# 64-slot expert jobs: halves turned by transposes and summed by VectorE, output halves folded in one step

**Profile.** How to read it: one execution, slowest core, us unless ns; L and a number is a source line. 1 busy time by engine, 2 the same in 40 slices (tenths; PEclk the granted TensorE clock), 3 DMA queues, 4 the chain that set the end, 5 groups by cost and what they waited for, 6 DMA issues and landing times.

```text
span 1690.6 us, 27185 instructions
## 1 busy us (share of the span) xinstructions
PE 1528.4 (90%) x10366; PEld 1106.2 (65%) x10366; DVE 823.5 (49%) x1399; ACT 638.8 (38%) x1002; POOL 154.9 (9%) x237
## 2 busy tenths in 40 slices
PE   5889999998787999989987699999999998989994
PEld 2667777776675888779975487448834784434783
DVE  3436666667516545442204497029802891000895
ACT  1222222222114444423322386138712782111784
POOL 0033333334000000001100100000000000000001
PEclk9889999999898999989996799999999999999997
DMA  9631111104857552643237499999999998999982
GB/s 398 260 159 47 45 47 47 47 3 159 271 235 313 198 194 80 250 201 140 104 126 323 169 380 358 420 421 421 390 385 421 422 381 344 422 421 421 421 344 87
DMA packets 63347, 434.29 MB, mean 257 GB/s; under 512 B 6912, under 2 KB 8064, under 8 KB 16256
## 3 DMA queue, kind: packets, MB, share of 16 engines
q1 hardware_dynamic: 54432, 403.20, 59.4%
q0 software_dynamic: 7216, 26.74, 4.5%
q10 hardware_dynamic: 1584, 2.73, 0.4%
HBM read 411.15 MB, written 21.50 MB: 256 GB/s over the span
## 4 chain that ended last, share of the span: by engine, by line
PE 73%; DVE 10%; issue 7%; DMA 6%; ACT 2%; POOL 1%; DVEq 0%; POOLq 0%; ACTq 0%; SPq 0%
PE PS L942 20%; PE PS L972 11%; PE PS L1019 7%; PE PS L692 5%; PE PS L1089 4%; PE PS L669 3%; PE PS L1037 3%; DMA MIX<-w_mod 2%; PE PS L1026 2%; PE PS L1094 2%; PE PS L649 2%; PE PS L775 1%; PE PS L633 1%; DVE MIX L1869 1%; PE PS L755 1%
## 5 line engine op out<-in xcount | busy, mean ns | idle before, releaser
L1727 DVE TENSOR_TENSOR LO<-W,HI 128x1024 fp32r<-128x1024 f32 x332 | 394.4, 1222 | 94.1 <-ACT HI L1212 71.9
L1212 ACT ACTIVATE HI<-W 128x1024 fp32r<-128x1024 f32 x332 | 345.1, 1059 | 84.7 <-PE PS L942 45.1
L942 PE MATMUL PS<-HI,XHI 128*128 128x512 f32 x528 | 214.6, 406 | 21.4 <-ACT XHI L1410 11.2
L942 PE MATMUL PS<-HI,XLO 128*128 128x512 f32 x528 | 208.8, 395 | 0.0
L1019 PE MATMUL PS<-W 128*64 128x512 f32 x704 | 172.8, 614 | 2.3 <-issue 2.3
L942 PE MATMUL PS<-LO,XHI 128*128 128x512 f32 x528 | 157.6, 393 | 0.4 <-DVE LO L1727 0.3
L2175 DVE TENSOR_TENSOR W<-W,PS 128x128 f32<-128x128 f32 x44 | 12.7, 288 | 295.2 <-ACT W L1521 295.2
L942 PEld LDWEIGHTS PS<-HI,XHI 128*128 128x128 f32 x528 | 100.8, 191 | 45.6 <-issue 14.5
L942 PEld LDWEIGHTS PS<-LO,XHI 128*128 128x128 f32 x528 | 99.4, 189 | 24.3 <-DVE LO L1727 2.8
L942 PEld LDWEIGHTS PS<-HI,XLO 128*128 128x128 f32 x528 | 100.9, 191 | 19.5
L1019 PEld LDWEIGHTS PS<-W 128*64 128x64 f32 x704 | 48.1, 139 | 84.4 <-issue 81.7
(11 more groups left out here) (327 smaller groups left out, 2263.0 us busy)
## 6 DMA issues: line engine op xcount, KB each, us to landing
W<-w_exp SPq DMA_DIRECT2D x265, 1024.0 KB, 11.8
W<-w_ffn SPq DMA_DIRECT2D x33, 1024.0 KB, 4.8
MIX<-w_mod SPq DMA_DIRECT2D x28, 1024.0 KB, 12.5
W<-w_mod SPq DMA_DIRECT2D x20, 1024.0 KB, 11.8
W<-w_rkv SPq DMA_DIRECT2D x8, 1792.0 KB, 7.4
W<-w_qkv SPq DMA_DIRECT2D x8, 1536.0 KB, 8.0
x_rows<-ZERO POOLq DMA_DIRECT2D x1, 6656.0 KB, 26.2
y_rows<-ZERO POOLq DMA_DIRECT2D x1, 6656.0 KB, 44.1
```

The source lines that it names most:

```text
L942: last = mm(PS[2 * (s % 2) + g], x[:, 2 * n + k, T * g:T * g + T], w[:, 512 * k:512 * k + 512], start=(n == 0 and k == 0 and i == 0 and le ...
L1212: fn(HI[:, u % NBUF], raw_unit(phase, u), ACT.Copy).then_inc(hi_ready, 1)
L1727: tt(LO[:, u % NBUF], raw_unit(phase, u), HI[:, u % NBUF].bitcast(F32), ALU.subtract)\
```

**Starting point.**

- time, median of 3: 1696.04 us (1688.21 to 1697.29)
- profiled execution: 1692.2 us, span in the trace 1690.6 us
- TensorE busy (matmul): 1528.4 us, 90% of the span
- VectorE, ScalarE busy: 823.5 us (49%), 638.8 us (38%)
- chain of waits: TensorE's share: 73% of the span
- mean granted clock of TensorE: 0.945 of full speed
- gate and up matmuls of light jobs (L1019): 704 records, 172.8 us
- down matmuls of light jobs (L1037): 352 records, 83.7 us
- the weight queue: 403.20 MB, 59.4% of the DMA engines' span

**Task.**

```python
def swiglu(x, wg, wu, wd):
    return (jax.nn.silu(x @ wg) * (x @ wu)) @ wd

def top2_moe_swiglu(x, router_w, router_b, exp_wg, exp_wu, exp_wd):   # D_MODEL = 1024, D_FF_EXPERT = 2816
    ...
    top_p, top_i = lax.top_k(probs, TOP_K)
    ...
    for e in range(N_EXPERTS):
        out = out + combine[:, e:e + 1] * swiglu(xt, exp_wg[e], exp_wu[e], exp_wd[e])
```

**Change tried.** In a light job, `fold` now makes four plain 128x128 transposes of `EV` into a whole bank, and VectorE adds the two halves with one `reduce_sum` from PSUM to a new SBUF tile `GU`. SiLU and the product read `GU` instead of PSUM. At the end of a light job ahead of a heavy one, ScalarE makes the heavy job's first two splits ahead of the copies to `YB` instead of behind them. The two output halves are folded after both copies, side by side on 128 partitions of one bank; one copy of 128x512 brings them to `YF`, which now is `EV[0]`, and two stores of 64x512 replace one of 64x1024. `stored` counts the stores accordingly.

```diff
--- before.py
+++ after.py
@@ -296,11 +296,13 @@
         R8 = {n: scratch(2, NE) for n in ("key", "rank", "less", "base", "shift")}
         R64 = [scratch(2, NE * NE).rearrange("p (a b) -> p a b", a=NE) for _ in range(2)]
         EV = [x.rearrange("p g f -> p (g f)") for x in (SG, HM)]
-        YF = extra[0:FEW, 0:D]
+        YF = EV[0]
         few = RING * LOAD + D
         XF = W[:, few:few + C * FEW].rearrange("p (c t) -> p c t", c=C)
         SL, HF = (W[:, few + C * FEW + 4 * FEW * n:few + C * FEW + 4 * FEW * (n + 1)]
                   .rearrange("p (n f t) -> p n f t", n=2, f=2) for n in range(2))
+        few += C * FEW + 8 * FEW
+        GU = W[:, few:few + 8 * FEW].rearrange("p (n f t) -> p n f t", n=2, f=4)
         JOBI = sb("JOBI", NJ + 1, I32)
         ROWI = sb("ROWI", 2 * G, I32).rearrange("p (g k) -> p g k", g=G)
         SHARE = sb("SHARE", 2 * G).rearrange("p (g k) -> p g k", g=G)
@@ -363,8 +365,12 @@
                                         [sem(f"pick_full{i}") for i in range(2 * G)])
         pick_act, pick_dve = sem("pick_act"), sem("pick_dve")
         raw_used, xf_ready, ev_ready = sem("raw_used"), sem("xf_ready"), sem("ev_ready")
-        fold_psum, sl_ready, hf_ready = sem("fold_psum"), sem("sl_ready"), sem("hf_ready")
-        yb_ready, yfold_psum, yf_ready = sem("yb_ready"), sem("yfold_psum"), sem("yf_ready")
+        fold_psum, gu_ready, sl_ready, hf_ready = sem("fold_psum"), sem("gu_ready"), sem("sl_ready"), sem("hf_ready")
+        yfold_psum, yf_ready = sem("yfold_psum"), sem("yf_ready")
+
+        def stored(h, l):
+
+            return 16 * h + 32 * l + 32
         y_out = sem("y_out")
         dve_order, act_order, pool_order = sem("dve_order"), sem("act_order"), sem("pool_order")
 
@@ -1023,8 +1029,8 @@
                 def fold(s):
                     pe.wait_ge(ev_ready, NS * l + s + 1)
                     for i in range(4):
-                        last = mm(PS[1 + 2 * (s % 2)][:, FEW * i:FEW * i + FEW], EV[s % 2][:, P * i:P * i + P], EYE,
-                                  start=True, stop=True)
+                        last = nc.tensor.transpose(PS[1 + 2 * (s % 2)][:, P * i:P * i + P],
+                                                   EV[s % 2][:, P * i:P * i + P], IDENT)
                     last.then_inc(fold_psum, 1)
 
                 def few_down(s):
@@ -1050,10 +1056,11 @@
                 turn_tokens(j + 1)
                 fold(NS - 1)
                 few_down(NS - 1)
-                pe.wait_ge(yb_ready, l + 1)
-                mm(PS[1][0:FEW], EYE, YB[:, 0:512], start=True, stop=True)
                 pe.wait_ge(down_free, j + 2)
-                mm(PS[3][0:FEW], EYE, YB[:, 512:D], start=True, stop=True).then_inc(yfold_psum, 1)
+                for half in range(2):
+                    last = mm(PS[1][FEW * half:FEW * half + FEW], EYE, YB[:, 512 * half:512 * half + 512],
+                              start=True, stop=True)
+                last.then_inc(yfold_psum, 1)
 
             pe.wait_ge(mod_ready, 3)
             swiglu("ffn", 0, 0, G)
@@ -1370,7 +1377,7 @@
             rows(1, 0, EARLY)
             norm(3, XT)
 
-            def swiglu(phase, base, h, groups, j=0):
+            def swiglu(phase, base, h, groups, j=0, l=0):
                 width = T * groups
 
                 def gate(s):
@@ -1378,7 +1385,7 @@
                     if not (phase == "ffn" and s == 0):
                         act.wait_ge(hm_ready, base + s)
                     if phase == "exp" and s == 0:
-                        act.wait_ge(y_free, 16 * j + 32)
+                        act.wait_ge(y_free, stored(h, l))
                     for g in range(groups):
                         last = fn(SG[:, g], PS[2 * (s % 2) + g][:, 0:FB], ACT.Silu)
                     last.then_inc(sg_ready, 1)
@@ -1494,9 +1501,9 @@
                     last = fn(XF[:, 4 * b:4 * b + 4], PS[6 + b].rearrange("p (c s) -> p c s", c=4)[:, :, 0:FEW], ACT.Copy)
                 last.then_inc(xf_ready, 1)
 
-            def heavy(h, j, then_light):
+            def heavy(h, j, l, then_light):
                 fn(WARM[:, 1:2], WARM[:, 0:1], ACT.Silu)
-                swiglu("exp", NS * h + NS, h, 1, j)
+                swiglu("exp", NS * h + NS, h, 1, j, l)
                 if then_light:
                     tokens_few(j + 1)
                 else:
@@ -1508,18 +1515,17 @@
                     last = fn(YB[:, 512 * half:512 * half + 512], PS[4 + half], ACT.Copy)
                 last.then_inc(down_free, 1)
 
-            def light(l, j, then_heavy):
+            def light(l, j, h, then_heavy):
                 fn(WARM[:, 1:2], WARM[:, 0:1], ACT.Silu)
-                act.wait_ge(y_free, 16 * j + 32)
+                act.wait_ge(y_free, stored(h, l))
 
                 def evict(s):
                     act.wait_ge(raw_used, FFN_LOADS * l + gu_unit(s, 3) // 2 + 1)
                     fn(EV[s % 2], PS[2 * (s % 2)], ACT.Copy).then_inc(ev_ready, 1)
 
                 def gate(s):
-                    act.wait_ge(fold_psum, NS * l + s + 1)
-                    fn(SL[:, s % 2], PS[1 + 2 * (s % 2)][:, 0:2 * FEW].rearrange("p (f t) -> p f t", f=2), ACT.Silu)\
-                        .then_inc(sl_ready, 1)
+                    act.wait_ge(gu_ready, NS * l + s + 1)
+                    fn(SL[:, s % 2], GU[:, s % 2, 0:2], ACT.Silu).then_inc(sl_ready, 1)
 
                 for s in range(NS):
                     if s:
@@ -1530,30 +1536,28 @@
                     tokens_few(j + 1)
                 else:
                     tokens_high(j + 1)
-                act.wait_ge(raw_used, FFN_LOADS * (l + 1))
-                fn(YB[:, 0:512], PS[4], ACT.Copy).then_inc(yb_ready, 1)
-                fn(YB[:, 512:D], PS[5], ACT.Copy).then_inc(down_free, 1)
-                if then_heavy is not None:
                     for u in range(AHEAD):
                         split("exp", u, then_heavy, j + 1)
+                act.wait_ge(raw_used, FFN_LOADS * (l + 1))
+                for half in range(2):
+                    last = fn(YB[:, 512 * half:512 * half + 512], PS[4 + half], ACT.Copy)
+                last.then_inc(down_free, 1)
                 act.wait_ge(yfold_psum, l + 1)
-                for half in range(2):
-                    last = fn(YF[:, 512 * half:512 * half + 512], PS[1 + 2 * half][0:FEW], ACT.Copy)
-                last.then_inc(yf_ready, 1)
+                fn(YF, PS[1], ACT.Copy).then_inc(yf_ready, 1)
 
             for u in range(AHEAD):
                 split("exp", u)
             act.wait_ge(jobs_ready, 1)
             heavies = act.value_load(JOBI[0:1, NJ:NJ + 1], min_val=NHEAVY, max_val=NHEAVY + NOVER)
             tokens_high(0)
-            heavy(0, 0, True)
+            heavy(0, 0, 0, True)
             with act.Fori(0, 2) as i:
-                light(i, 2 * i + 1, i + 1)
-                heavy(i + 1, 2 * i + 2, True)
-            light(2, 5, None)
-            light(3, 6, NHEAVY - 1)
+                light(i, 2 * i + 1, i + 1, i + 1)
+                heavy(i + 1, 2 * i + 2, i + 1, True)
+            light(2, 5, 3, None)
+            light(3, 6, 3, NHEAVY - 1)
             with act.Fori(NHEAVY - 1, heavies) as h:
-                heavy(h, h + NLIGHT, False)
+                heavy(h, h + NLIGHT, NLIGHT, False)
             for g in range(G):
                 act.wait_ge(pick_full[2 * g], 16)
                 fn(PICK[g][:, 0], PICK[g][:, 0], ACT.Copy, scale=SHARE[:, g, 0:1]).then_inc(pick_act, 1)
@@ -1665,8 +1669,9 @@
                 src = x_jobs[j] if isinstance(j, int) else x_jobs[bass.ds(j, 1)].rearrange("a s d -> (a s) d")
                 pool.dma_start(XN, src).then_inc(xn_full, 16)
 
-            def rows_of(j, n):
-                return y_rows[SLOTS * j:SLOTS * j + n] if isinstance(j, int) else y_rows[bass.ds(SLOTS * j, n)]
+            def rows_of(j, n, cols=slice(0, D)):
+                return y_rows[SLOTS * j:SLOTS * j + n, cols] if isinstance(j, int) else \
+                    y_rows[bass.ds(SLOTS * j, n), cols]
 
             def heavy(j):
                 pool.wait_ge(xt_psum, j + 1)
@@ -1678,7 +1683,9 @@
                 pool.wait_ge(xt_psum, j + 1)
                 tokens_in(j + 1)
                 pool.wait_ge(yf_ready, l + 1)
-                pool.dma_start(rows_of(j, FEW), YF).then_inc(y_free, 16)
+                for half in range(2):
+                    pool.dma_start(rows_of(j, FEW, slice(512 * half, 512 * half + 512)),
+                                   YF[FEW * half:FEW * half + FEW]).then_inc(y_free, 16)
 
             pool.wait_ge(y_free, 32)
             pool.wait_ge(hn_sbuf, 4)
@@ -1699,7 +1706,7 @@
             light(3, 6)
             with pool.Fori(NHEAVY - 1, heavies) as h:
                 heavy(h + NLIGHT)
-            pool.wait_ge(y_free, 16 * heavies + 16 * (NLIGHT + 2))
+            pool.wait_ge(y_free, stored(heavies, NLIGHT))
             tt(ZERO[:, 0:1], ZERO[:, 0:1], ZERO[:, 0:1], ALU.add).then_inc(zero_ready, 1)
             pool.wait_ge(zero_ready, 2)
```

(6 more changed lines are left out.)

**Predicted.** TensorE was taken to bound the light jobs, with weight loading as second limit; 26 us saved, less 4 (chain), 4 (job ends) and 5 (weight waits), gave 13 us: 1683 us predicted, between 1673 and 1692.

**After the run.** The kernel now needs 0.64% less time.

The changed kernel takes 1686.89 us (median of 20 executions, 1680.72 to 1695.68) against 1696.37 us before (median of 20). The ratio is 0.9936, with a 95% interval of 0.9918 to 0.9955: 0.6% less, or about 10.9 us by the ratio (9.5 us by the medians).

The account below looks back on a forecast made before the run.

Parts of the forecast that it names:

- the fold: In light slices, four transposes take 0.43 us where TensorE was held 1.04: 0.6 us less in 44 slices, 26 us.
- the longer chain: In light slices, VectorE's sum (0.7 us), SiLU and product take about 1.6 us, nearly hidden: 0.1 us a slice, 4 us lost.
- the job ends: At four light job ends, the exposed sum and splits ahead of the eviction lose about 1 us each, 4 us.
- the weight queue: In two light jobs in a row, weight loads limit the 11 us saving to about 6; 5 us go to waits.
- The way to the other side: VectorE's sum over 1 us and later stores stall each slice and make following jobs wait: 1699 us; no chance given.
- the ring of loads: Buffered weight loads, drained in light jobs and refilled in heavy ones; about three loads there when the second light job ended.

Follow-up runs that it names:

- second trace: The changed kernel run once more without alteration, beside the kernel without waits for stores: 1684.92 us, ratio 0.9929 to the kernel before.

**Why the prediction was right, and where its terms were off.**

The prediction was 1683 us, 13 us below the kernel before. The measured gain is 10.9 us (ratio 0.9936, 0.9918 to 0.9955), at 1686.89 us. The main cause stands as forecast: four transposes hold TensorE for 0.58 us where four f32 matmuls held it for 1.04, VectorE adds the halves beside it, and TensorE bounds a light slice as long as weights are there, so that the slice went from 6.34 to 5.89 us. That the sum of the terms came so near is in part luck: the fold was put too high by some 8 us, the longer chain and the job ends too high as losses by 7 us, and the weight queue too low by 3 us.

- **The fold.** Forecast were 0.43 us instead of 1.04, 0.6 us less in each of 44 slices, 26 us. Measured were 0.58 us (start of the transposes to start of the next matmuls), and the slice went from 6.34 to 5.89 us: 0.45 us, or 18 us over the 40 intervals between folds; what the four last folds save is in the job ends below. This is the mis-sized term. The 0.43 came from the weight loads of eight transposes in a row (0.86 us); four transposes have 0.42 us of weight loads too, but the next matmuls start 0.16 us behind them. With the transposes and the sum alone the slice took the same 5.89 us, and the kernel 1689.4 us beside 1700.45 of the kernel before on the same chip (ratio 0.9920, 0.9882 to 0.9958). The Trainium skill, "TensorE: Matmul & The Clock Gate", under Terms, says that the transpose mode is four times as fast for FP32. The trace agrees in direction: 0.42 us of weight loads for four 128-column transposes, 0.97 us for four 64-column f32 matmuls with two records each.
- **The longer chain behind the fold.** Forecast were 0.7 us for the sum, and 4 us lost in all. The sum took 0.69 us, and nothing was lost: it, SiLU (0.31 us) and the product (0.29 us) end 1.47 us after the transposes, and the down matmuls start 1.77 us after them, as before. The way to the other side that the prediction named, a sum of over 1 us that stalls every slice and two stores that land later, did not come: the two stores of a light job had both landed 6.6 to 7.1 us after the first of them was issued, and the one store before took 6.3 to 6.8 us.
- **The job ends.** Forecast was 1 us at each of four, from the exposed sum and from splits ahead of the eviction. From the last fold to the heavy job's first matmul it went from 6.3 to 6.6 us, and with the new job end alone it was 6.2 us. So the splits cost nothing; the exposed sum (0.69 us), less what the shorter fold gives, would account for the 0.3 us. With the new job end alone the kernel took 1695.72 us beside 1700.45 (ratio 0.9969, 0.9941 to 0.9997), so it may bring some microseconds, which the forecast had as a loss. It isn't the main cause: with the transposes and the sum but the old job end the ratio was 0.9920.
- **The weight queue.** Forecast was that the ring of loads runs dry at the end of the two light jobs in a row, and 5 us go back. Measured were 8.0 us: five slices of 6.86 to 7.45 us instead of 5.89 (7.2 us), and 0.8 us in the last one. Three loads of 1 MB in 7.45 us are 422 GB/s (3 x 1.0486 MB / 7.45 us), the 420 to 422 GB/s at which the queue ran there. The kernel before had no such wait. The Trainium skill, "DMA: Bandwidth & Descriptors", "Where 436 GB/s comes from", puts the ceiling of the fabric at 435 GB/s, and the trace is just under it. The same section says that for transfers between HBM and SBUF a lower limit of about 358 GB/s binds; the 420 to 422 GB/s of these loads, with one core at work, are above that, and the measurement decides.
- **The sum.** By the traces it is 0.45 us times 40 intervals between folds (18 us), less 0.3 us at three job ends ahead of a heavy job (0.9 us) and 8.0 us of weight waits: 9.1 us. The two traces are 9.9 us apart from the first light job to the end of the last heavy one, the measured times 10.9 us. But this sum leaves out the stores, and between these two traces they cancel almost by chance: at the start of the first light job the changed kernel lost 5.1 us more to the heavy job's store, in the two light jobs in a row it lost 4.3 us less, and the rest of the stretch was 1.5 us shorter. A part of those 4.3 us is the granted clock. TensorE idled about as long in both kernels ahead of the second of these jobs, 3.06 us in the changed one and 3.25 us before; behind it the first slice took 5.89 us at a granted clock of 1.00 in the one, and 8.01 us instead of 6.34 in the other, where from 1496 to 1498 us the clock was 0.50.

That the queue takes weight time back, and that it is not only the job ends or the stores that do, was tested from two sides. With light jobs that loaded half of each tile (which leaves out half of the weights, so that the result is not the reference's), every slice of the changed kernel took 5.89 us, and the changed kernel was 13.3 us below the kernel before with the same half loads (15 us by the ratios, 16.3 us in the traces). With the waits for stores taken away, which by an estimate from the trace cost about 23 us with the lower clock behind them, only 13 to 14 us came back, and weight waits filled the second light job in a row, where nine slices took 6.45 to 7.95 us, six of them 7.45 or 7.46 us. All in all the slices lost 24 us to weights there, against 8.0 us: that is 16 us which the queue took of the saved waits, and with the 12 us by which the trace got shorter from the first light job to the last heavy one, these waits were worth some 28 us (an estimate from these traces). The kernel before without its waits for stores was not run.

What the prediction did not see is how much of the whole hangs on stores. In the traces with full loads some light jobs are longer by several microseconds because the previous job's store lands late; the first light job of the changed kernel took 5.3 us more than with half loads, in its second trace 7.6 us more. The store that this job waits for landed in 3.8 us in the two traces with the old fold and full loads, and in 7.4 to 8.8 us in the four with transposes and full loads. No light slice has run ahead of that store, and with half loads it landed in 3.6 us with either fold. Whether and how the change has to do with it is open; it was not tested. If it has, it costs about 5 us that the terms above don't hold.

**What to carry to other kernels.**

When an engine is the bound of a stage but its input comes from a buffer that drains there, count what the buffer holds: a faster stage gains only until the buffer is empty, and beyond that it runs at the pace of the queue (7.45 us a slice instead of 5.89 here). A term taken from a long row of small operations leaves out the gap behind a short one; take it from start to start of the neighbours. And a step moved to an idle engine is free as long as its chain fits under the work that the bounding engine has meanwhile (1.47 us under 1.77 us here).

**What the runs showed of the hardware.**

- A wait of TensorE was followed by its lower clock. In the kernel before, TensorE had idled 5.64 us for a store to land, and the granted clock from 1414 to 1419 us was 0.50, the lower of the two levels (1.2 GHz); the next fold took 1.97 us instead of 1.10, and the slice 9.36 us instead of 6.34. With an idle time of 2.21 us at the same place, in the half-load run, the fold took 1.10 us and the slice 6.34. In between it went either way: 3.06 us of idle time in the changed kernel left the clock at 1.00, and after 3.25 us in the kernel before it was 0.50 for a while. This is the clock from 1414 to 1419 us of the kernel before (columns as above, the granted clock ahead of the DMA share):

```profile
1414.00:1419.00 5.00, 4.98 (x16) 2.79 (x18) 0.29 (x1) 0.28 (x1) 0.00 (x0) 0.50 0.70 292
```

- Weights that come just in time did not lower the clock: with two gaps of about 0.55 us in each slice, TensorE's granted clock stayed at 1.00 from 1520 to 1535 us of the changed kernel.
- In the two light jobs in a row the stores of output rows landed later while the weight queue ran at its full rate: in the kernel before, the one at their start took 8.5 us with full loads and 5.0 us with half loads, and the one between them 6.3 and 3.0 us. It is no rule: the store of the heavy job ahead of the second light job took 4.1 us with full loads and 4.4 us with half loads.
